# Moving the start addresses of the fp32r activation and weight buffers by 4 to 36 bytes

### Which function is being tuned?

```python
h = rms_norm(x, g); z = h @ w_in                      # 1024 -> 10 parts (q, gates, values, u/v)
a = hgrn2_mixer(...); b = spatial_gating(...)
x = x + rms_norm((sig(ga) * (a @ w_a) + sig(gb) * (b @ w_b)) @ w_out, g2)
x = x + rms_norm((silu(h2 @ w_gate) * (h2 @ w_up)) @ w_down, g3)     # 1024 -> 2816 -> 1024
x = x + (p @ w_ple) * sig(x @ w_ple_gate)
# second stack: depth 2, adaptive shift and scale from c @ w_ada
x = x + g * (fft_2d(h).real @ w_o);        x = x + g * swiglu(h)     # layer 0
x = x + g * (retention(h @ w_in) @ w_out); x = x + g * swiglu(h)     # layer 1
out = modulate(rmsnorm(x, final_g), shf, scf)
```

### What was edited?

`w_lo`, `ht` and `gt` get a few columns more, and the tensor that the code uses begins 1 to 9 elements into its buffer. `LEAD` counts elements of 4 bytes: `w_lo` starts 32 bytes in, `ht_hi` 8, `ht_lo` 4, `gt_hi` 36, `gt_lo` 16, `w_hi` 0. To make room, everything at or above 56, 88, 96, 104, 112, 134 and 156 KB moves up by 64 bytes for each of these edges that it has reached (so `w_lo` by 64 bytes, what lies above 156 KB by 448). No instruction is added or removed, and no shape is changed.

```diff
+LEAD = {"w_hi": 0, "w_lo": 8, "ht_hi": 2, "ht_lo": 1, "gt_hi": 9, "gt_lo": 4}
...
         def sb(name, kb, shape, dt=F32):
-            return nc.alloc_sbuf_tensor_at(name, shape, dt, offset=int(base + kb * 1024))
+            off = 64 * sum(kb >= edge for edge in (56, 88, 96, 104, 112, 134, 156))
+            return nc.alloc_sbuf_tensor_at(name, shape, dt, offset=int(base + kb * 1024) + off)
+
+        def behind(name, kb, n, size):
+            lead = LEAD[name]
+            return sb(name, kb, [P, n * size + lead], F32R)[:, lead:lead + n * size].rearrange("p (a b) -> p a b", a=n)
...
-        w_hi = sb("w_hi", 24, [P, WS, 2048], F32R)
-        w_lo = sb("w_lo", 56, [P, WS, 2048], F32R)
-        ht = [sb("ht_hi", 96, [P, KT, S], F32R), sb("ht_lo", 104, [P, KT, S], F32R)]
-        gt = [sb("gt_hi", 112, [P, FT, S], F32R), sb("gt_lo", 134, [P, FT, S], F32R)]
+        w_hi = behind("w_hi", 24, WS, 2048)
+        w_lo = behind("w_lo", 56, WS, 2048)
+        ht = [behind("ht_hi", 96, KT, S), behind("ht_lo", 104, KT, S)]
+        gt = [behind("gt_hi", 112, FT, S), behind("gt_lo", 134, FT, S)]
```

### What did one profiled run look like?

The page is one execution under the profiler, slowest core; times in us unless marked ns, Lnnn a source line. Parts: engine busy times, 40 slices in busy tenths (PEclk is TensorE's granted clock), DMA queues, the critical chain, the costliest instruction groups (busy, mean ns, idle before and its releaser), DMA issues.

```text
span 1130.7 us, 14049 instructions
## 1 busy us (share of the span) xinstructions
PE 1121.9 (99%) x5824; PEld 958.3 (85%) x5824; DVE 848.1 (75%) x971; ACT 544.5 (48%) x552; POOL 31.3 (3%) x51
## 2 busy tenths in 40 slices
PE   9999999999999999999999999999999999999997
PEld 7998998888888888888888888889988888888886
DVE  7899879977676767566677677479977866767675
ACT  6756456624644344355645353453433435434432
POOL 1000000000100000000000000000001000000000
PEclk9999999999999999999999999999999999999999
DMA  8864553457566778544477768557763664877760
GB/s 292 307 244 149 200 184 138 153 190 299 186 250 272 283 275 307 206 147 149 149 254 269 300 259 325 194 210 289 294 221 112 242 242 162 306 291 262 308 234 38
DMA packets 37967, 259.82 MB, mean 230 GB/s; under 512 B 4240, under 2 KB 4752, under 8 KB 7440
## 3 DMA queue, kind: packets, MB, share of 16 engines
q1 hardware_dynamic: 36000, 251.67, 60.3%
q0 software_dynamic: 1616, 7.08, 1.7%
q10 hardware_dynamic: 288, 0.17, 0.1%
HBM read 257.86 MB, written 1.05 MB: 229 GB/s over the span
## 4 chain that ended last, share of the span: by engine, by line
PE 97%; DVE 1%; issue 1%; DMA 1%; ACT 0%; SPq 0%; POOLq 0%; POOL 0%; DVEq 0%
PE pair L488 28%; PE pair L481 20%; PE pair L571 12%; PE pair L553 12%; PE pair L518 5%; PE pair L514 5%; PE pair L591 4%; PE tp L639 3%; PE tp L727 3%; PE tp L1010 1%; PE tp L754 1%; PE tp L986 1%; DMA raw<-stream 1%; PE pair L854 1%; PE pair L948 1%
## 5 line engine op out<-in xcount | busy, mean ns | idle before, releaser
L1470 DVE TENSOR_TENSOR w_lo<-raw,w_hi 128x2048 fp32r<-128x2048 f32 x180 | 409.4, 2288 | 79.3 <-ACT w_hi L1038 78.9
L1038 ACT ACTIVATE w_hi<-raw 128x2048 fp32r<-128x2048 f32 x180 | 344.5, 1917 | 229.1 <-DMA raw<-stream 133.2
L488 PE MATMUL pair<-w_hi,ht_lo 128*128 128x512 f32 x456 | 177.9, 390 | 0.0
L488 PE MATMUL pair<-w_lo,ht_hi 128*128 128x512 f32 x456 | 177.6, 389 | 0.0
L488 PE MATMUL pair<-w_hi,ht_hi 128*128 128x512 f32 x456 | 177.4, 389 | 0.0
L1479 DVE SCALAR_TENSOR_TENSOR raw<-raw,crow 128x1024 f32<-128x1024 f32 x112 | 132.3, 1219 | 0.3 <-DMA raw<-stream 0.3
L488 PEld LDWEIGHTS pair<-w_hi,ht_lo 128*128 128x128 f32 x456 | 85.6, 188 | 18.0 <-DVE ht_lo L1530 0.5
L488 PEld LDWEIGHTS pair<-w_lo,ht_hi 128*128 128x128 f32 x456 | 85.6, 188 | 17.9
L488 PEld LDWEIGHTS pair<-w_hi,ht_hi 128*128 128x128 f32 x456 | 85.6, 188 | 17.5
L481 PE MATMUL pair<-w_hi,ht_lo 128*128 128x512 f32 x328 | 92.6, 404 | 0.0
L1156 ACT ACTIVATE prod<-pair 128x512 f32<-128x512 f32 x33 | 19.7, 598 | 149.6 <-PE pair L488 149.6
(11 more groups left out here) (318 smaller groups left out, 1807.0 us busy)
## 6 DMA issues: line engine op xcount, KB each, us to landing
raw<-stream SPq DMA_DIRECT2D x236, 1024.0 KB, 4.9
raw<-stream SPq DMA_DIRECT2D x8, 256.0 KB, 6.3
xres<-x SPq DMA_DIRECT2D x2, 512.0 KB, 5.0
prow<-rows POOLq DMA_DIRECT2D x1, 1024.0 KB, 9.2
xres<-x POOLq DMA_DIRECT2D x2, 512.0 KB, 5.1
dt<-decay POOLq DMA_DIRECT2D x1, 1024.0 KB, 9.1
csr<-dft POOLq DMA_DIRECT2D x1, 768.0 KB, 6.0
sgw<-sg_wT POOLq DMA_DIRECT2D x1, 512.0 KB, 5.6
```

The source lines that it names most:

```text
L488: mm = pe.matmul(pair[use % 2][:, t, :], a[:, 4 * c + k, t * P:(t + 1) * P], b[:, w % WS, k * 512:(k + 1) * 512], start=(c == 0 and k == 0 ...
L1038: sc.activation(w_hi[:, w % WS, :], raw[:, n % RAW, :], ACT.Copy).then_inc(hi_done, 1)
L1470: v.tensor_tensor(w_lo[:, w % WS, :], raw[:, n % RAW, :], whi32[:, w % WS, :], ALU.subtract).then_inc(raw_done, 1)
```

### How fast was the old version?

| | before |
|---|---|
| device time, median of 3 | 1132.79 us (1132.59 to 1133.33) |
| span of the profiled execution | 1130.7 us |
| PE busy | 1121.9 us (99%) |
| DVE busy | 848.1 us (75%) |
| ACT busy | 544.5 us (48%) |
| DMA moved | 259.82 MB, mean 230 GB/s |
| granted TensorE clock | nine tenths or more of full speed in all 40 slices |

### What was predicted before the run?

The prediction took TensorE to bound the kernel, with the chain of waits on it for 97% of the span. Its terms on the path summed to 0 us, so the time would stay at 1132.8 us, range 1131.0 to 1137.0.

### Faster or slower?

Run time went up by 1.5%.

The kernel with the change takes 1149.99 us (median of 4 runs, 1149.8 to 1150.4), the kernel before 1133.06 us in the runs beside it: a ratio of 1.0149 (95% interval 1.0137 to 1.0162). It is slower by 17 us. The profiled execution has a span of 1148.0 us, before 1130.7 us.

The account below looks back on a forecast made before the run.

Parts of the forecast that it names:

- TensorE bounds the kernel: Whole kernel: chain of waits on TensorE for 97% of the span; matmuls 120 ns at 256 columns, 227 ns at 512.
- VectorE's pass on `w_lo`: VectorE writing w_lo: 2288 ns, 79.3 us idle before it over 180 chunks; a few per cent more would stay hidden.
- The change adds no instruction. It can only alter how fast an operand is read or written from another start address.: All operands: only start addresses could alter read or write speed; the sum on the path was put at 0 us.
- So ht and gt as loaded operands should cost nothing more: Products loading ht and gt: no added cost, since L948 loads at 0 to 12 bytes past 64 kept 120 ns.
- twelve matmuls of 256 columns: L948, loading tiles of tt 0, 8, 4 and 12 bytes past a multiple of 64: 120 ns apart, as in L518.
- The rival that the prediction named: About 1,280 512-column matmuls streaming w_lo: 6.7 ns each, 8.5 us, about 1141 us; slower by over 0.2% had chance 0.21.

### Why was the prediction wrong?

The main cause of the slowdown is the distance in SBUF between the streamed and the loaded operand of a 512-column matmul. Before, it was a multiple of 256 bytes in all products with weights, and one matmul followed the other after 227.3 ns on average. The change moved the buffers against each other by multiples of 64 bytes and by leads of 4 to 36 bytes, and the mean step became 231.8 ns, which over 3,760 steps is the 17.0 us. With the moves by 64 bytes alone, without a lead, the kernel took 1147.93 us; with a single move by 64 bytes between the weights and all that lies above them, 1152.68 us and 233.2 ns per step; with all buffers moved together by 64 or by 32 bytes, 1132.95 and 1133.2 us and 227.3 ns. That a start inside a 64-byte block costs nothing by itself is shown for 32 bytes only; starts 4, 8, 16 or 36 bytes in with all distances kept were not tried.

Point by point:

- That TensorE bounds the kernel, at 227 ns per 512 columns and 120 ns per 256, was right, and it is why 4.5 ns more per matmul show in full: PE's busy time grew by 17.7 us, the kernel by 17 us.
- That VectorE's pass on `w_lo` would not lengthen or would stay hidden was right: 2288 ns before and after.
- The step that failed is "The change adds no instruction. It can only alter how fast an operand is read or written from another start address." It looked at each operand by itself and asked where it starts. It had the moves by 64 bytes in the diff and gave them no term in the sum, although they shift `w_hi`, `w_lo`, `ht` and `gt` against each other. The moves alone made 14.7 of the 17 us, and all that the mean step at 512 columns lost (231.8 ns with the moves alone and with the whole change).
- The step after it, "So ht and gt as loaded operands should cost nothing more", was read from twelve matmuls of 256 columns, and that evidence does not carry over. In the trace before, these took 120 ns at loads 0 to 12 bytes past a multiple of 64, and after the change, which moved `tt_hi` by 320 and the streamed `cs` by 448 bytes, they take 119 ns. Matmuls of 512 columns react otherwise: with `ht` alone 8 and 12 bytes in, their steps with `ht` rose to 230 ns and the kernel took 1140.05 us, 6.8 us more. The case that was taken as a sample was of another shape than the 3,760 steps that carry the time. The trace before held a nearer one: twelve matmuls of 512 columns, which spread the gates over the rows, load the tile `ones`, which lies 32 bytes past a multiple of 256 bytes from what streams, and where two of them follow each other at once the step is 229 to 231 ns, not 227. They are too few and too isolated to prove anything, but they hinted at it.
- The rival that the prediction named, a ragged start of the streamed `w_lo` for 8.5 us in all, had the direction and not the mechanism: 32 bytes off for all buffers alike costs nothing (1133.2 us), while `w_lo` alone 32 bytes in took 1146.88 us, and a kernel with no ragged start at all was the slowest. That its price of 6.7 ns per matmul on `w_lo` came near the 7.8 ns measured with `w_lo` alone 32 bytes in (234.8 against 227.0 ns) is luck: the matmuls on `w_hi`, which it left out, lost 2.5 ns each (230.0 against 227.4 ns).

What in the chip makes the distance matter is argued, not shown. In the trace the load of the next tile starts with the stream of the current one (both at 310.17 us in the run with the single move by 64 bytes, in its timeline below) and takes 188 ns, while some 233 ns pass from one start to the next. Two reads of SBUF run side by side then, and their relative position seems to decide how smoothly. The runs do not say which of the two is held up, nor by what, nor whether what counts is the distance to a matmul's own tile or to the next one, which is loaded while it streams.

```profile
310.17 0.39 PE L495 MATMUL pair<-w_hi,ht_lo 128*128 128x512 f32 x1
310.17 0.19 PEld L495 LDWEIGHTS pair<-w_hi,ht_hi 128*128 128x128 f32 x1
310.40 0.39 PE L495 MATMUL pair<-w_hi,ht_hi 128*128 128x512 f32 x1
310.40 0.19 PEld L495 LDWEIGHTS pair<-w_lo,ht_hi 128*128 128x128 f32 x1
```

The Trainium skill ("SBUF — State Buffer", section "Who interferes with whom") gives TensorE two read ports, one for the moving operand and one for the weight load, and calls them independent. By that, the distance between the two operands would not matter; the 233.2 ns against 227.3 ns of these runs say that it does, and the measurement decides.

### What carries over to other kernels?

Where TensorE is the bound and fp32r matmuls of 512 columns follow each other back to back, lay out the buffers so that streamed and loaded operands are a multiple of 256 bytes apart; it is the distance that counts, not the absolute address, and the loss in these runs was 3 to 6 ns of 227 per matmul concerned, 0.6 to 1.8% of the kernel. Padding that is put between buffers for any other reason should come in 256 bytes. When a diff moves buffers, ask what it does to pairs of operands that are read together, and check a sample from the trace for the shape that carries the time.

### What did the hardware show that was not expected?

- A distance that is off a multiple of 256 bytes is called out of step here. 64 and 128 bytes out of step cost about the same (233.2 and 232.5 ns per step on average), and 8 to 12 bytes already half of that (230.4 ns with `ht`, where 227.3 is the pace in step; in that run the starts were ragged too, so for these few bytes the two are not told apart). 256 bytes cost nothing (27.25 us for 120 matmuls).
- The pace has a memory. With all that lies above the weights moved by 64 bytes, the steps of the retention, in step itself, right after out-of-step products were, in the starts of the trace, 224, 231, 236, 228, 233, 231 and then 226, 227, 227, 226, 227 ns. In step, the row settles at 227. Out of step it does not: with the whole change the eleven steps in a block of the same stage were 225, 236, 228, 235, 235, 230, 230, 226, 230, 233 and 233 ns, the same row in three blocks of twelve matmuls. In the kernel before, the first block of the stage, after 0.6 us without a new matmul, began with 236, 229, 232 and 231 ns before it settled, so out-of-step products are not the only thing that upsets the pace.
- Short matmuls do not follow the rule. In the `feat` stages, with 256 columns, the mean step was 119.9 ns before and with all buffers moved alike, 117.8 ns with everything above the weights moved by 64 bytes, 119.7 ns with 128 bytes, and 121.2 ns with the change. Over the 948 steps that is from 2 us gained by being out of step to 1.2 us lost, hidden under the loss at 512 columns.
